# Later sigmoids in a stick-breaking loop, halved splits, and gate rows without one-row products

**Profile.** The page is one execution under the profiler, slowest core; times in us unless marked ns, Lnnn a source line. Parts: engine busy times, 40 slices in busy tenths (PEclk is TensorE's granted clock), DMA queues, the critical chain, the costliest instruction groups (busy, mean ns, idle before and its releaser), DMA issues.

```text
span 743.1 us, 12343 instructions
## 1 busy us (share of the span) xinstructions
PE 683.2 (92%) x5124; PEld 514.0 (69%) x5124; DVE 390.0 (52%) x617; ACT 290.4 (39%) x425; POOL 53.9 (7%) x96
## 2 busy tenths in 40 slices
PE   4999998999978677777999999999999999999996
PEld 3897888653423121223999989998988888888885
DVE  3677776332110100104867987655876765665653
ACT  4245430241111010004676552578366544344532
POOL 0010000000000000000048650000000000000000
PEclk9999999799998798889999999999999999999998
DMA  9999999989999999999944534411654545664001
GB/s 369 426 423 417 387 392 415 427 343 424 427 427 426 426 427 427 424 426 427 365 191 160 209 120 161 171 58 62 228 210 158 217 144 206 227 227 168 3 1 56
DMA packets 29568, 208.10 MB, mean 280 GB/s; under 512 B 3266, under 2 KB 3522, under 8 KB 4676
## 3 DMA queue, kind: packets, MB, share of 16 engines
q1 hardware_dynamic: 29508, 207.26, 69.1%
HBM read 206.20 MB, written 1.05 MB: 279 GB/s over the span
## 4 chain that ended last, share of the span: by engine, by line
PE 67%; DMA 19%; DVE 6%; ACT 4%; issue 3%; SPq 1%; DVEq 0%; ACTq 0%
PE psum L429 65%; DMA raw<-in_w_exp 10%; DMA X<-in_w_exp 4%; DMA raw<-in_w_in 3%; DMA early<-in_w_ada_q 3%; PE psum L437 2%; DVE wlo L503 1%; DVE acc L525 1%; ACT whi L492 1%; ACT gates L1945 1%; SPq L468 0%; DVE X L2500 0%; ACT L1941 0%; DVE gates L2181 0%; DVE psum L2129 0%
## 5 line engine op out<-in xcount | busy, mean ns | idle before, releaser
L429 PE MATMUL psum<-XB,whi 128*128 128x256 f32 (+1 forms) x1216 | 267.1, 309 | 3.8 <-DVE XB L2163 1.6
L429 PEld LDWEIGHTS psum<-XB,whi 128*128 128x128 f32 x1216 | 197.4, 191 | 19.2 <-issue 3.9
L429 PE MATMUL psum<-XB,wlo 128*128 128x256 f32 x736 | 207.5, 282 | 0.0
L503 DVE TENSOR_TENSOR wlo<-raw,whi 128x2048 fp32r<-128x2048 f32 (+1 forms) x84 | 164.0, 1992 | 28.8 <-ACT whi L492 28.6
L492 ACT ACTIVATE whi<-raw 128x2048 fp32r<-128x2048 f32 (+1 forms) x77 | 135.3, 1798 | 47.4 <-PE psum L429 32.5
L429 PEld LDWEIGHTS psum<-XB,wlo 128*128 128x128 f32 x736 | 140.3, 191 | 0.2
L429 PE MATMUL psum<-raw,G 128*32 128x512 f32 x448 | 61.5, 666 | 20.1 <-DMA raw<-in_w_exp 11.7
L429 PEld LDWEIGHTS psum<-raw,G 128*32 128x32 f32 x448 | 14.0, 116 | 60.8 <-issue 31.5
L429 PE MATMUL psum<-whi,FH 128*128 128x512 f32 (+1 forms) x132 | 50.7, 384 | 0.0
L429 PE MATMUL psum<-whi,FL 128*128 128x512 f32 (+1 forms) x132 | 50.6, 384 | 0.0
L429 PE MATMUL psum<-wlo,FH 128*128 128x512 f32 (+1 forms) x132 | 50.6, 383 | 0.0
(11 more groups left out here) (374 smaller groups left out, 834.6 us busy)
## 6 DMA issues: line engine op xcount, KB each, us to landing
raw<-in_w_exp SPq DMA_DIRECT2D x85, 1024.0 KB, 25.5
raw<-in_w_ff SPq DMA_DIRECT2D x32, 1024.0 KB, 5.4
raw<-in_w_in SPq DMA_DIRECT2D x22, 1024.0 KB, 7.2
raw<-in_w_ada SPq DMA_DIRECT2D x15, 1024.0 KB, 10.6
raw<-in_w_in_t SPq DMA_DIRECT2D x8, 1024.0 KB, 19.4
X<-in_w_exp SPq DMA_DIRECT2D x5, 1024.0 KB, 26.0
rawx<-in_w_exp SPq DMA_DIRECT2D x4, 1024.0 KB, 16.7
raw<-in_w_out SPq DMA_DIRECT2D x4, 1024.0 KB, 5.3
```

What stands on the lines that cost most here:

```text
L429: return e.matmul(o, l, r, start=start, stop=stop, skip_group_check=True)
L503: e.tensor_tensor(wlo[j % NS][:, x], ring[slot[i]][:, x], whi[j % NS][:, x], ALU.subtract).then_inc(*steps_(("lo", j, x.start // 1024), *[ ...
```

**Old kernel.**

| what | value |
|---|---|
| time, median of 3 runs | 746.59 us |
| profiled execution, its own time | 746.17 us |
| its span in the profile | 743.1 us |
| TensorE busy | 683.2 us (92%) |
| VectorE busy | 390.0 us (52%) |
| ScalarE busy | 290.4 us (39%) |
| moved by DMA | 208.10 MB, mean 280 GB/s |
| chain that ended last | PE 67%, DMA 19%, DVE 6%, ACT 4%, issue 3% |

**Computes.**

```python
# first block: adaptive modulation, six rows of 1024 from c
mod = silu(c) @ w_ada + b_ada
sh_m, sc_m, gt_m, sh_f, sc_f, gt_f = split(mod, 6)
x = x + gt_m * mix
h = modulate(rmsnorm(x, norm_ffn_g), sh_f, sc_f)
x = x + gt_f * hierarchical_moe(h, ...)

# second block
# stick-breaking: 8 heads of 64
log_beta = log_sigmoid(z)
log_rem = where(mask, log_beta - z, 0)
between = reversed_exclusive_cumsum(log_rem)
o_sb = where(mask, exp(log_beta + between), 0) @ v
# gated recurrence: 4 heads of 128
o_hg = rmsnorm_2(hgrn2(...), hg_norm_g) * silu(g_hg)
g_a = sigmoid(gate_sb + bg[:D]);  g_b = sigmoid(gate_hg + bg[D:])
merged = g_a * (o_sb @ w_o_sb) + g_b * (o_hg @ w_o_hg)
h = x + merged @ w_out
```

**Modification.** It moves the second group of eight sigmoids (`sig` 8) from the end of step 5 to step 6 of the loop on ScalarE, ahead of that step's weight split. VectorE multiplies them with `o_hg` two at a time in steps 7 and 8, instead of one in each of the steps 5 to 8. The split of the gated heads into high and low parts goes in two halves, and TensorE waits for each input of a product where it is first used. For the gate rows, GpSimd adds the bias row to the first row of `acc`, and TensorE's two one-row products are left out; so are two warming products (`pe_awake`) ahead of the ranks. The sums for block 11 are cut in two, between the first residual tiles (`XT`).

```diff
@@ -512,11 +512,12 @@
                 if kind == "w":
                     low_part(e, i, lo_dve)
 
-        def dve_products(e, b, k):
+        def dve_products(e, b, k, cs=range(4)):
             s, i = acc[b % 2], ai[(b, k)]
             r = ring[slot[i]]
-            e.wait_ge(*landed(i))
-            for c in range(4):
+            if cs[0] == 0:
+                e.wait_ge(*landed(i))
+            for c in cs:
                 x, m = r[:, 512 * c:512 * c + 512], cact[:, 4 * k + c:4 * k + c + 1]
                 if k + c == 0:
                     x = e.tensor_scalar(s[:, :], x, m, None, ALU.mult)
@@ -604,10 +605,8 @@
         def pe_gate_row(e, banks, b):
 
             p = banks.take(e, ("ada", b))
-            e.wait_ge(*loaded("gtf"))
-            mm(e, p[:, :], ones[0:1, :], GTF[0:1, 512 * (b % 2):512 * (b % 2) + 512], True, False)
-            e.wait_ge(*at(("acc", b)))
-            mm(e, p[:, :], ones[:, :], acc[b % 2][:, :], False, True).then_inc(*moe_pe(("ada_sum", b), ("accread", b)))
+            e.wait_ge(*at(("biased", b)))
+            mm(e, p[:, :], ones[:, :], acc[b % 2][:, :], True, True).then_inc(*moe_pe(("ada_sum", b), ("accread", b)))
 
         def act_gate_row(e, b):
             e.wait_ge(*at(("ada_sum", b)))
@@ -967,8 +966,9 @@
             e.wait_ge(*loaded("table"))
             e.tensor_tensor(RS, bank("shift")[:, 0:36], RB, ALU.add).then_inc(*mix_dve(("read", "shift"), "RS"))
             dve_products(e, 11, 0)
-            dve_products(e, 11, 1)
             for n in range(8):
+                if n in (1, 2):
+                    dve_products(e, 11, 1, range(2 * n - 2, 2 * n))
                 e.wait_ge(*at(("mix_sum", n)))
                 e.wait_ge(*at(("x0", "T", n // 2)))
                 e.scalar_tensor_tensor(out=XT[:, n, :], in0=ps[n % 4][:, 256 * (n // 4):256 * (n // 4) + 256],
@@ -1288,6 +1288,11 @@
                              scale=AF[:, c:c + 1]).then_inc(*moe_act(*[("read", ("g", g, q)), ("G", g, q)] if c % 2 else []))
 
         def pool_moe(e):
+            e.wait_ge(*loaded("gtf"))
+            for b in (10, 11):
+                e.wait_ge(*at(("acc", b)))
+                e.tensor_tensor(acc[b % 2][0:1, :], acc[b % 2][0:1, :], GTF[0:1, 512 * (b % 2):512 * (b % 2) + 512], ALU.add).then_inc(
+                    *mix_pool(("biased", b)))
             for n in X1:
                 e.wait_ge(*at(n))
             overflow(e, "pool", None, None)
@@ -1471,7 +1476,6 @@
             for b in (10, 11):
                 pe_gate_row(e, Banks([b - 9]), b)
             p = Banks([3]).take(e, "rank")
-            pe_awake(e, p, 2)
             e.wait_ge(*at("mask"))
             mm(e, p[:, 0:32], C["su"], MK[:, 0, :], True, True)
             mm(e, p[:, 32:64], ones[:, :], MK[:, 0, :], True, False)
@@ -1845,14 +1849,17 @@
                     e.activation(zs[h % 2], bank(("z", h))[:, 0:384], ACT.Exp).then_inc(*hyb_act(("read", ("z", h)), ("w_exp", h)))
                 if i < 7:
                     act_z(e, i + 1)
+                if i == 6:
+                    act_sigmoids(e, 8)
                 act_pieces(e, SB_HIGH[i])
                 if i == 4:
                     for hd in range(4):
                         e.wait_ge(*at(("hgo", hd)))
                     e.wait_ge(*at(("wread", w2(21))))
-                    e.activation(XH[:, 4:8, :], hgg[:, :, :], ACT.Copy).then_inc(*hyb_act(("cat2H", 4)))
-                if i in (2, 5):
-                    act_sigmoids(e, 0 if i == 2 else 8)
+                    for c in (4, 6):
+                        e.activation(XH[:, c:c + 2, :], hgg[:, c - 4:c - 2, :], ACT.Copy).then_inc(*hyb_act(("cat2H", c)))
+                if i == 2:
+                    act_sigmoids(e, 0)
                 if i == 3:
                     e.wait_ge(*at(("sbv", 0)))
                     e.activation(sbq[:, 0, :], bank(("sbv", 0))[:, 0:256], ACT.Copy).then_inc(*hyb_act(("read", ("sbv", 0)), "sb_first"))
@@ -2068,16 +2075,17 @@
                     dve_z(e, i + 1)
                 dve_pieces(e, SB_LOW[i])
                 if i == 4:
-                    e.wait_ge(*at(("cat2H", 4)))
-                    e.tensor_tensor(XL[:, 4:8, :], hgg[:, :, :], XH[:, 4:8, :], ALU.subtract).then_inc(*hyb_dve(("cat2", 4)))
+                    for c in (4, 6):
+                        e.wait_ge(*at(("cat2H", c)))
+                        e.tensor_tensor(XL[:, c:c + 2, :], hgg[:, c - 4:c - 2, :], XH[:, c:c + 2, :], ALU.subtract).then_inc(
+                            *hyb_dve(("cat2", c), ("cat2", c + 1)))
                 if i <= 4:
                     dve_gate(e, 8 if i < 3 else 12, (i - 1) % 2)
-                if 5 <= i <= 8:
-                    f = 8 + 2 * (i - 5)
-                    g = flat(gates[:, f:f + 2, :])
-                    e.wait_ge(*at(("o_hg", i - 5)))
+                for k in {7: (0, 1), 8: (2, 3)}.get(i, ()):
+                    g = flat(gates[:, 8 + 2 * k:10 + 2 * k, :])
+                    e.wait_ge(*at(("o_hg", k)))
                     e.wait_ge(*at(("sig", 8)))
-                    e.tensor_tensor(g, g, bank(("o_hg", i - 5))[:, :], ALU.mult).then_inc(*hyb_dve(("read", ("o_hg", i - 5))))
+                    e.tensor_tensor(g, g, bank(("o_hg", k))[:, :], ALU.mult).then_inc(*hyb_dve(("read", ("o_hg", k))))
                 if i == 6:
                     e.wait_ge(*at(("cat2H", 0)))
                     e.tensor_tensor(XL[:, 0, :], sbq[:, 0, :], XH[:, 0, :], ALU.subtract).then_inc(*hyb_dve(("cat2", 0)))
@@ -2379,12 +2387,11 @@
         def pe_narrow(e, banks, j, cs, q, name):
             p = bank(name) if cs[0] % 4 else banks.take(e, name)
             e.wait_ge(*at(("lo", j)))
-            for c in cs:
-                if c < 5:
-                    e.wait_ge(*at(("cat2", c)))
             h, l = whi[j % NS], wlo[j % NS]
             for n in (2 * q, 2 * q + 1):
                 for c in cs:
+                    if n == 2 * q:
+                        e.wait_ge(*at(("cat2", c)))
                     w = slice(512 * (c % 4) + 128 * n, 512 * (c % 4) + 128 * n + 128)
                     i = mm3(e, p[:, 256 * (n % 2):256 * (n % 2) + 256], (h[:, w], l[:, w]), (XH[:, c, :], XL[:, c, :]),
                             c % 4 == 0 and n % 2 == 0, c % 4 == 3)
```

**After the run.** About level: a run takes 0.3% more time than it did.

The kernel is slower by a small, measured amount: 748.17 us median (20 runs) against 745.76 us for the kernel before in the same comparison (20 runs), ratio 1.003 with a 95% interval of 1.0016 to 1.0043.

A forecast was written before the change was run, and what follows sets the result against it. TensorE was taken to pace the router stage, with saturated DMA behind it, and to be almost always busy in the loop. From 746.6 us, -2.5 + 5.3 = +2.8 us; predicted 749.5 us, range 744.5 to 754.5.

The forecast's parts named there:

- The router stage: Router stage: TensorE's path some 8 us shorter, but only the pause in saturated transfers given back, 0.63 x 4 = 2.5 us.
- The first bank wait: Stick-breaking loop: fourth gated product reaches its bank at 517.3, VectorE reads it at about 520.4; new wait of 3.5 us.
- The two small gains: Stick-breaking loop: halving the gated heads saves about 0.5 us; later sigmoids free the exponential TensorE waited 0.85 us for.
- The last value product: Stick-breaking loop: needs the third gated product's bank, read behind two weight splits (4.48 us); starts near 530 instead of 524.70.
- the clock as an addition: TensorE in the loop's two waits: some more time on top of +2.8 us if the clock falls; no size given.

**Why the prediction was right.**

The forecast was a loss of 2.8 us, as a gain of 2.5 us in the router stage and a loss of 5.3 us in the stick-breaking loop; 2.2 to 2.4 us of loss were measured (748.17 us against 745.76 us, ratio 1.003, interval 1.0016 to 1.0043). The stated range, 744.5 to 754.5 us, holds gains and losses alike, so that the time lies in it says little; what bears the account is that both parts came out near their sizes. (746.6 us and the sum of 2.8 us give 749.4 us, not the 749.5 us that were stated.)

**The main cause.** The loop became 5.04 us longer (46.65 to 51.69 us from its first table load to the first merged copy), because TensorE came twice to a PSUM bank that VectorE had not yet read: 3.19 us before the fourth gated product and 1.69 us before the last value product. In the first case ScalarE's copy, which VectorE needs first, stood behind the moved sigmoids with their two table loads, and a weight split. In the second VectorE's multiplication of the third gated product had been moved behind two weight splits of 4.48 us together. With both moves undone, the sigmoids back in step 5 and that multiplication ahead of the splits, the loop took 46.68 us and the kernel was 2.5 us faster than before the change; with the multiplication alone ahead of the splits the loop took 49.97 us, with the sigmoids alone back 52.46 us. So each move by itself is enough to make TensorE wait, and undoing the one named in the change's title alone brings nothing back. The loop's 5.04 us, less the 2.0 to 2.7 us of the router stage, are the loss that was measured.

**The router stage: right.** It was said that TensorE's path there would be some 8 us shorter, that transfers run without a gap before and after, and that therefore only the pause in them (DMA share 0.37 in 4 us, 2.5 us) could be given back. The rank products began 7.9 us earlier (140.25 us, before 148.18 us). A new wait of 2.56 us for VectorE's mask stands before them, which was not forecast, and they ran at a granted clock of 0.50; VectorE read the ranks 6.8 us earlier. The share in the stretch of the pause rose to 1.01, and the loop began 2.73 us earlier; with the router part alone the kernel was faster by 2.0 us (ratio 0.9973, interval 0.9959 to 0.9988). That the gain is capped by the pause rests on the full share behind it in both traces; its size lies between 0.9 and 3.1 us by the times. Which of the pieces of this part was needed to close the pause (the one-row products, the warming products, the split sums) was not tried apart.

**The first bank wait: right.** Before the fourth gated product, TensorE was to wait 3.5 us for the bank that VectorE reads late behind the moved sigmoids; it waited 3.19 us. With ScalarE's two copies put ahead of the sigmoids that wait was gone.

**The two small gains: right, without effect.** Halved heads were to save some 0.5 us and the later sigmoids a wait of 0.85 us. Both waits (0.52 and 0.85 us) are gone in the changed kernel, and the bank waits behind them took the time back.

**The last value product: right.** It was to wait for the bank of the third gated product, which VectorE now reads behind two weight splits, and to start 5.3 us later than its place in the loop before; it started 44.06 us behind the first table load instead of 39.01 us (485.69 to 524.70), 5.05 us later. The wait before it was only 1.69 us, because TensorE came to it late: the work between the two waits took 7.49 us instead of 5.94 us at the lower clock.

**The step that failed: the clock as an addition.** The prediction said that the time would grow by "some more if the clock falls in the two waits". The clock fell to 0.50 (1.2 GHz) behind the first wait, and the time grew by nothing more: the 1.55 us lay ahead of a bank wait that was there anyway, and made that wait shorter. With ScalarE's copies put first, all of TensorE's work between the third and the last value product ran at 1.00, and the last one still started 44.07 us behind the first table load, not earlier. With the third gated product's multiplication ahead of the splits there was no second wait, and the fall counted: 7.44 us between the two products instead of 5.94 us. That no loss was added in the changed kernel is so in part luck: it hung on the second wait being there. In the two kernels in which one wait of TensorE had grown to 3.18 or 4.22 us right before the stage's last run of products, the same fall came fully into the time: 10.17 and 10.25 us from the last value product to the first merged copy instead of 7.63 us. With the wait of 3.18 us filled with six products whose result is unused, that stretch was 7.65 us again (526.22 to 533.87). The Trainium skill, page "TensorE: Matmul & The Clock Gate", section "HAM oscillation — how this bites in real kernels", tells of matmuls that start at the lower clock after a wait for data. The traces of the kernels with waits of 3.18 and 4.22 us agree: the first group of eight matmuls behind the wait took 1.55 us instead of 0.87 us. In the changed kernel the first matmuls behind 3.19 us idle ran at full rate, and the clock fell some 0.9 us later.

**What the banks stand for.** The waits can't be dropped to win the time back: without them TensorE would write over sums that VectorE has not read. The Trainium skill, page "PSUM — Partial Sum Buffer", section "PSUM bank collisions raise a hardware error", asks that PSUM be guarded with semaphores by bank and quadrant, or more simply by bank. No run here shows a collision, since every kernel kept these waits.

**What to carry to other kernels.**

When work is moved later in an in-order engine's program, follow the buffers that stand behind it: the moved sigmoids and products were off TensorE's path, but the reads that free PSUM banks stood behind them. Look for a second holder before undoing the first: here each of two moves held TensorE, and undoing one alone made the loop 1.7 us shorter or 0.8 us longer. A shorter path ahead of a stage whose transfers already take all the time (share 1.01 here) gave back about the pause that it closed, 2.0 to 2.7 us of 6.8 us.

**What the runs showed of the hardware that was not expected.**

- No one length of idle time divides the rows in which the clock fell from those in which it did not. Behind idle times of 3.19, 3.18 and 4.22 us the granted clock fell to 0.50 for a few us; behind 2.13 us (with two copies of ScalarE ahead of the sigmoids), 1.87 us (in the router stage before the change) and 1.69 us (the second wait of the changed kernel, some 8 us behind a fall) it stayed at 1.00. But behind 2.56 us, ahead of the rank products of the changed kernel, it was 0.50, and in the kernel before it fell to 0.50 at about 138 us with no idle time at all, during the first one-row products. In the expert stage, where TensorE waits again and again for 1.3 to 1.5 us, it falls too: from 260 to 350 us the mean was 0.86 in the kernel before and 0.89 in the changed one.
- In the changed kernel the first matmuls after the wait of 3.19 us still ran at full rate: the slower ones begin some 0.9 us later, at 518.69.
- Six float32 matmuls of 128x512 in a wait (2.74 us busy, 0.60 us left idle) held the clock at 1.00 and were worth 2.5 us in the loop, without moving the product that TensorE waited for. Four matmuls of the same shape ahead of the ranks in the kernel before took 3.51 us, at 0.50.

The rows: two of the kernel before, then two of the changed one.

```profile
144.83 3.51 PE L429 MATMUL psum<-cst 128*128 128x512 f32 x4
144.00:148.00 4.00, 4.00 (x6) 1.67 (x5) 0.00 (x0) 0.69 (x2) 0.00 (x0) 0.50 1.01 426
```
```profile
140.00:144.00 4.00, 3.75 (x13) 2.92 (x13) 2.72 (x9) 0.00 (x0) 0.00 (x0) 0.50 1.02 432
518.69 0.63 PE L429 MATMUL psum<-XB,whi 128*128 128x256 f32 x2
```
